# Moving the first tap of a short convolution from VectorE to ScalarE, with the running sum in a PSUM bank

### What is the reference?

```python
q, k, v, z_a, gate_b, gate_c, h_b, z_b, u, v_c, z_c, g = _split_cols(xn @ w_in)
conv_in = gate_c * h_b
...
def _causal_conv(prev, xc, w):           # depthwise, 3 taps, 512 channels
    t = xc.shape[1]
    xp = jnp.concatenate([prev, xc], axis=1)
    out = w[0] * xp[:, 0:t]
    for r in range(1, CONV_K):
        out = out + w[r] * xp[:, r:r + t]
    return out, xp[:, t:]
...
y_b = silu(z_b) * (gate_b * conv_out)    # then y_b @ w_out_b, gated, summed with A and C
```

### What does the change do?

The first tap leaves DVE: ACT computes `w0 * row` (an activation with a scale per partition) into the PSUM bank that held hb, after DVE has formed the product from it. DVE adds the second tap in place in that bank, and the third from the bank into the SBUF buffer co. Both of these now stand in DVE's gb step instead of its hb step. The bank of hb is held until the third tap (`co2`), and co is taken one step later.

```diff
                 def hb():
                     it["ps2"] = psum_dense.take()
-                    it["ps2"].until = ("ce", key)
-                    it["co"] = tmps.take()
-                    it["co"].until = ("pb", key)
+                    it["ps2"].until = ("co2", key)
                     do("b_hb", it)
 
                 def gb():
                     it["ps3"] = psum_dense.take()
                     it["ps3"].until = ("cg", key)
+                    it["co"] = tmps.take()
+                    it["co"].until = ("pb", key)
                     do("b_gb", it)
...
+        def taps_of(tl, ps):
+
+            n, c0 = tl.n_prompt, tl.c0
+            parts = [("P", ps[:, 0:n], [CE[:, c0 + r:c0 + r + n] for r in range(3)])]
+            if tl.sample:
+                parts.append(("S", ps[:, n:n + 128].rearrange("p (n t) -> p n t", t=TS), [CES[:, :, r:r + TS] for r in range(3)]))
+            return parts
...
+                elif what == "b_hb":                      # on ACT
+                    si, l, tl, c = it["si"], it["l"], it["tl"], it["c"]
+                    key = (si, l, "zb", tl.t, c)
+                    ps2, w0 = PSB[it["ps2"].index], CW[:, l * 12 + c:l * 12 + c + 1]
+                    if it["first"] and si > 0:
+                        q.wait_ge(*at("ce0", (si, l, c)))
+                    q.wait_ge(*at("ce", key))
+                    for x, out, rows in taps_of(tl, ps2):
+                        act.activation(out, rows[0], AF.Copy, scale=w0).then_inc(
+                            up("co", key + ("P",) if tl.sample and x == "P" else key), 1)
...
                 elif what == "b_hb":                      # on DVE, behind the product
-                    for x, out, rows in parts:
-                        dve.tensor_scalar(out, rows[0], wcol[0], None, op0=ALU.mult).then_inc(up("co", key + (x, 0)), 1)
-                    for x, out, rows in parts:
-                        q.wait_ge(*at("co", key + (x, 0)))
-                        dve.scalar_tensor_tensor(out, rows[1], wcol[1], out, op0=ALU.mult, op1=ALU.add).then_inc(up("co", key + (x, 1)), 1)
-                    for x, out, rows in parts:
-                        q.wait_ge(*at("co", key + (x, 1)))
-                        dve.scalar_tensor_tensor(out, rows[2], wcol[2], out, op0=ALU.mult, op1=ALU.add).then_inc(up("co", key + (x, 2)), 1)
...
                 elif what == "b_gb":                      # on DVE
+                    q.wait_ge(*at("co", key))
+                    for x, out, rows in taps_of(tl, ps2):
+                        dve.scalar_tensor_tensor(out, rows[1], wcol[1], out, op0=ALU.mult, op1=ALU.add).then_inc(up("co1", key + (x,)), 1)
+                    q.wait_ge(*free(it["co"]))
+                    for x, out, rows in taps_of(tl, ps2):
+                        to = co[:, n - 128:n].rearrange("p (n t) -> p n t", t=TS) if x == "S" else co[:, 0:tl.n_prompt]
+                        q.wait_ge(*at("co1", key + (x,)))
+                        dve.scalar_tensor_tensor(to, rows[2], wcol[2], out, op0=ALU.mult, op1=ALU.add).then_inc(
+                            up("co2", key + ("P",) if tl.sample and x == "P" else key), 1)
                     q.wait_ge(*at("ps", it["ps3"]))
-                    q.wait_ge(*at("co", key + ("S" if tl.sample else "P", 2)))
+                    q.wait_ge(*at("co2", key))
                     dve.tensor_tensor(co[:, 0:n], ps3[:, 0:n], co[:, 0:n], op=ALU.mult).then_inc(up("cg", key), 1)
```

More of the change, by code:

```diff
@@ L1201, in _ @@
                     n, c0, e = tl.n_prompt, tl.c0, it["before"]
-                    gc, co = TMPS[it["gc"].index], TMPS[it["co"].index]
-                    ps2 = PSB[it["ps2"].index]
-                    wcol = [CW[:, l * 12 + r * 4 + c:l * 12 + r * 4 + c + 1] for r in range(3)]
+                    gc, ps2 = TMPS[it["gc"].index], PSB[it["ps2"].index]
                     q.wait_ge(*at("d_wmt", (L - 1, False)))
@@ L1218, in _ @@
                                           gc[:, n:n + 128].rearrange("p (n t) -> p n t", t=TS), op=ALU.mult).then_inc(up("ce", key), 1)
[L1219 to L1225, removed]
@@ L1234, in _ @@
                     if tl.sample:
                         q.wait_ge(*prior("scout", l - 1))
+                        q.wait_ge(*at("ce", key))
                         dve.tensor_copy(SCO[:, c, :].rearrange("p (n r) -> p n r", r=2), CES[:, :, 8:10]).then_inc(up("c32", (l, c)), 1)
                 elif what == "b_gb":
-                    tl = it["tl"]
-                    key = (it["si"], it["l"], "zb", tl.t, it["c"])
-                    n, co, ps3 = tl.n, TMPS[it["co"].index], PSB[it["ps3"].index]
+                    si, l, tl, c = it["si"], it["l"], it["tl"], it["c"]
@@ new lines, in _ @@
+                    key = (si, l, "zb", tl.t, c)
+                    n, co = tl.n, TMPS[it["co"].index]
+                    ps2, ps3 = PSB[it["ps2"].index], PSB[it["ps3"].index]
+                    wcol = [CW[:, l * 12 + r * 4 + c:l * 12 + r * 4 + c + 1] for r in range(3)]
+                    q.wait_ge(*at("co", key))
+                    for x, out, rows in taps_of(tl, ps2):
+                        dve.scalar_tensor_tensor(out, rows[1], wcol[1], out, op0=ALU.mult, op1=ALU.add).then_inc(up("co1", key + (x,)), 1)
```

### What did one profiled run look like?

How to read it: one execution, slowest core, us unless ns; L and a number is a source line. 1 busy time by engine, 2 the same in 40 slices (tenths; PEclk the granted TensorE clock), 3 DMA queues, 4 the chain that set the end, 5 groups by cost and what they waited for, 6 DMA issues and landing times.

```text
span 3261.3 us, 55657 instructions; the slowest of 8 cores (3246.3 to 3261.3 us)
## 1 busy us (share of the span) xinstructions
PE 2918.0 (89%) x18119; PEld 1591.1 (49%) x18308; DVE 1595.6 (49%) x2799; ACT 1103.7 (34%) x2090; POOL 1248.9 (38%) x1296
## 2 busy tenths in 40 slices
PE   3899898998689989998999997689989998999899
PEld 1455565554345544554554453344545554554454
DVE  2734736444283266247326622473376248426733
ACT  3323424342333253243225321422342243225321
POOL 0632533434164335426433532253244325432532
PEclk8899999999799999999999998799999999999999
DMA  7454565788736344533633446425354443545342
GB/s 160 78 109 85 94 121 105 136 151 149 153 67 120 74 75 89 102 68 69 120 75 74 85 84 135 93 54 100 62 94 87 85 75 66 102 75 94 57 91 72
DMA packets 71606, 308.47 MB, mean 95 GB/s; under 512 B 17184, under 2 KB 28448, under 8 KB 42016
## 3 DMA queue, kind: packets, MB, share of 16 engines
q0 software_dynamic: 43968, 262.29, 44.9%
q1 hardware_dynamic: 27360, 42.61, 4.5%
HBM read 555.86 MB, written 19.15 MB: 176 GB/s over the span
## 4 chain that ended last, share of the span: by engine, by line
PE 76%; DVE 10%; issue 6%; ACT 2%; POOL 2%; DMA 2%; SPq 2%; DVEq 0%; POOLq 0%; ACTq 0%
PE ps L798 45%; PE ps L970 12%; PE ps L983 6%; PE ps L938 4%; PE ps L902 4%; DVE tmp L1227 3%; DVE xnT L1131 2%; POOL bt L1361 2%; DVE tmp L1119 1%; PE ps L861 1%; PE ps L892 1%; DVE tmp L1230 1%; DMA CW<-cw 1%; PE ps L809 1%; DVE tmp L1233 1%
## 5 line engine op out<-in xcount | busy, mean ns | idle before, releaser
L798 PE MATMUL ps<-xnT,ring 128*128 128x384 bf16 (+5 forms) x9833 | 1903.4, 341 | 127.9 <-DVE xnT L1131 71.5
L798 PEld LDWEIGHTS ps<-xnT,ring 128*128 128x128 bf16 x9888 | 934.8, 99 | 910.2 <-issue 221.6
L1294 DVE SCALAR_TENSOR_TENSOR tmp<-tmp,ps 128x384 f32<-128x384 f32 (+3 forms) x552 | 321.2, 583 | 839.1 <-ACT tmp L1101 566.0
L1101 ACT ACTIVATE tmp<-ps,BGH 128x384 f32<-128x384 f32 (+3 forms) x552 | 333.6, 604 | 826.7 <-PE ps L798 813.8
L1320 POOL DMA_DIRECT2D ring<-wp x240 | 136.5, 569 | 736.0 <-PE ps L826 374.7
L1361 POOL TENSOR_TENSOR bt<-PA,BIAS 128x512 bf16<-128x512 f32 x296 | 389.3, 1344 | 46.4 <-ACT PA L1056 45.5
L1419 POOL TENSOR_TENSOR tmp<-tmp 128x384 f32<-128x384 f32 (+3 forms) x184 | 193.3, 1051 | 518.0 <-DVE tmp L1294 517.8
L983 PE MATMUL ps<-MBR,ring 128*128 128x384 bf16 (+3 forms) x1456 | 277.2, 340 | 3.3 <-POOL MBR L1419 2.7
L1419 POOL TENSOR_TENSOR MBR<-tmp 128x384 bf16<-128x384 f32 (+3 forms) x184 | 194.3, 1056 | 202.1 <-DVE tmp L1294 198.7
L997 ACT ACTIVATE tmp<-ps 128x512 f32<-128x512 f32 (+3 forms) x200 | 99.3, 497 | 464.4 <-PE ps L798 456.2
L1056 ACT ACTIVATE PA<-ps 128x512 f32<-128x512 f32 x296 | 167.2, 596 | 231.4 <-POOL bt L1361 128.2
(11 more groups left out here) (107 smaller groups left out, 2571.4 us busy)
## 6 DMA issues: line engine op xcount, KB each, us to landing
ring<-wp POOLq DMA_DIRECT2D x132, 1024.0 KB, 8.8
ring<-wp POOLq DMA_DIRECT2D x96, 1152.0 KB, 10.0
xT<-xp SPq DMA_DIRECT2D x24, 256.0 KB, 12.1
ring<-wp POOLq DMA_DIRECT2D x12, 512.0 KB, 5.0
yp<-tmp SPq DMA_DIRECT2D x16, 256.0 KB, 6.4
sko<-ck SPq DMA_DIRECT2D x4, 960.0 KB, 15.9
svo<-cv SPq DMA_DIRECT2D x4, 960.0 KB, 21.5
xT<-xp SPq DMA_DIRECT2D x16, 192.0 KB, 15.4
```

The costliest lines, as they stand in the source:

```text
L798: mm = pe.matmul(out, w[:, k, c0:c0 + nc_], xnT[:, k, cols], start=(k == 0), stop=(k == NCH - 1))
L1101: act.activation(TMPS[tg.index][:, 0:tl.n], PSB[psg.index][:, 0:tl.n], AF.Tanh, bias=BGH[:, bcol:bcol + 1], scale=0.5).then_inc(up("tgh", ...
L1294: dve.scalar_tensor_tensor(tg[:, 0:n], tg[:, 0:n], 1.0, PSB[it["psa"].index][:, 0:n], op0=ALU.add, op1=ALU.mult).then_inc(up("tg", key), 1)
```

### How fast was the old version?

| what | value |
|---|---|
| time, median of 3 runs | 3260.27 us (3258.13 to 3264.99) |
| the profiled execution: its time, and its span on the slowest core | 3262.84 us, 3261.3 us |
| busy in the span: PE, DVE, ACT, POOL | 2918.0, 1595.6, 1103.7, 1248.9 us |
| mean granted PE clock, slowest core | 0.965 of full |
| 1200 to 1260 us (stage of branch B): PE, DVE, ACT, POOL busy of 60.00 us | 48.89, 53.25, 19.30, 40.01 us |
| the same three stretches of 20 us: granted PE clock | 0.97, 0.94, 0.91 |
| 1320 to 1400 us (gates): PE, DVE busy of 80.00 us; clock | 79.70, 22.22 us; 1.00 |
| first tap on DVE (L1227), prompt part: count, busy, mean | x92, 203.5 us, 2212 ns |

### Faster or slower?

The edit saved 5.3% of the run time.

The kernel takes 3089.73 us instead of 3259.56 us: a ratio of 0.9474, 95% interval 0.9456 to 0.9493, that is 170 us less. (All ratios here leave out executions in which one die ran at a visibly lower clock; times named for a single run are those of undisturbed executions.)

The account below looks back on a forecast made before the run. PE was taken to set the end almost everywhere, except in branch B's stage, where it waits with DVE behind the waits. About 85 us of waits plus some 20 us of clock gave 3260 - 105 = 3155 us, range 3110 to 3215.

Parts of the forecast that it names:

- DVE is behind both waits of PE: Branch B stage: DVE causes PE's waits for POOL's bias product (88.0 us) and for gb's bank (32.6 us).
- DVE loses some 270 us; taps 2 and 3 come to about 0.55 to 0.7 us: DVE's convolution taps: first taps leave, the others shorten from 1444 ns (384 columns); some 270 of DVE's 1595.6 us go.
- ACT gains about 65 us where it has room: Branch B stage: ACT takes about 108 operations of 0.6 us, 65 us, while busy 19.30 of 60 us.
- 203.5 us of relief: DVE in branch B: the change takes 203.5 us of first taps off it.
- Of the 120.6 us of the two waits about 85 go, the rest staying as POOL's own time: PE's waits for POOL's bias product and gb's bank, 120.6 us: about 85 go, the rest stays as POOL's own time.
- PE holds its clock better, worth 1 to 2 us in each of 12 layer steps, some 20 us: PE, waiting less, should hold its granted clock better: 1 to 2 us in each of 12 layer steps, some 20 us.
- ACT's in-order queue ties the engines together, 3290 us: Taps and exponentials block each other on ACT; 1.5 us lost in each of 92 tiles, near 3290 us; chance of slower 0.08.

### Why the prediction came out too high

The forecast was 3155 us with a range of 3110 to 3215; measured were 3089.73. The direction and the path were right, two sizes were too small.

The main cause of the measured gain: DVE's convolution taps no longer have all their tensors in SBUF, so they no longer wait for POOL. The run that isolates it kept all three taps on DVE, with the running sum in the PSUM bank; it took 0.944 (0.9304 to 0.9576) of the time of before, against 0.9474 for the whole change, and the new order of DVE's steps alone took 1.0008. From the other side, the kernel before with POOL's bias products left out showed the old taps at 486 ns instead of 3645 (first, 512 columns) and 618 instead of 1444 (second, 384 columns). In the kernel before itself, the 24 first taps of 512 columns that began inside a run of bias products took 3.73 to 5.07 us, and the 8 that began just ahead of one took 0.49 us. The Trainium skill says why in SBUF — State Buffer, Who interferes with whom: an operation of DVE with two SBUF inputs contends with a GpSimd instruction that reads SBUF, one in a 2-port mode, which `tensor_scalar` can enter, contends with GpSimd, both over a shared pair of ports, and one with at most one SBUF input outside these modes does not contend. The traces agree: 754 ns for the first tap into PSUM, beside the same POOL work.

Point by point:

- *DVE is behind both waits of PE.* Right. With five extra taps from PSUM on DVE (311 us in all) both waits came back, to 76.6 us for POOL's product and 97.3 us for gb's bank, and the kernel took 1.0169 of the time of before, with the taps themselves no longer held up by POOL and DVE as busy as before (1590.8 against 1595.6 us).
- *DVE loses some 270 us; taps 2 and 3 come to about 0.55 to 0.7 us.* Nearly right: 283.3 us, with 755 ns on 512 columns and 621 ns on 384.
- *ACT gains about 65 us where it has room.* It gained 48.0 us. But the forecast took this move as the source of 203.5 us of relief, and it was not: with the first tap on ACT and the sum in SBUF, the kernel took 0.9748 of the time of before, since the second tap then waited for POOL in its place (2243 instead of 955 ns on 512 columns). The relief came from where the running sum lies.
- *Of the 120.6 us of the two waits about 85 go, the rest staying as POOL's own time.* This is the first step that failed: it left 36 us to POOL's own time without a row that showed it. They fell to 12.4 us, so 108.2 went, and the same wait in the sample block's attention, 11.2 us that the sum had left out, went as well: 119.4 us. POOL's own time held PE for little: it was busy for 48.62 us of a stage of 72.32 and had stood idle behind DVE (20.0 us there, waiting for silu). In the stage of 57.94 us its 44.96 us still fit, and over the whole kernel PE's waits for the bias product came to 11.1 us.
- *PE holds its clock better, worth 1 to 2 us in each of 12 layer steps, some 20 us.* The second term that was too small. In the 12 stages of branch B PE's own work took 629.5 us instead of 677.4, 47.9 us less; an estimate from the granted clock of each stage before (busy time times the share that was missing) gives 41 us of it. In one of them PE had been idle for 12.0 of 72.3 us, and the granted clock was 0.95, a mean of its two levels (1.2 and 2.4 GHz); with 0.9 us idle of 57.9 it was 1.00, the higher level throughout, and PE's work shrank from 60.31 to 57.05 us. The profile before already showed more than 1 to 2 us: a clock of 0.97, 0.94 and 0.91 over three stretches of 20 us of one stage makes (0.03 + 0.06 + 0.09) x 20 = 3.6 us.
- The sum: the prediction had 85 + 20 = 105 us. In these 12 stages PE's idle time fell by 124.9 us and its own work by 47.9 us, together 172.8 us, as much as the two spans differ (172.3 us).
- *ACT's in-order queue ties the engines together, 3290 us.* Did not happen: over the whole kernel PE waited for ACT's exponentials once, for 1.6 us, and DVE waited only some 57 us in all for the first tap (28.4 + 24.2 + 4.7 for the three larger shapes), out of time in which it was idle anyway.

### What carries over to other kernels?

When an elementwise operation of DVE is much longer than another of its size, look in the timeline for a run of POOL beside it, and at where its operands lie: here an accumulator in a PSUM bank that was free at that moment took a chain of taps out of POOL's way without moving any work. Moving one operation to another engine can pass the collision on to the next operation that has its tensors in SBUF; here it gave less than half of the gain. When the engine behind a wait of PE has idle time of its own, ask what that engine waits for before leaving a part of the wait in place (here 119.4 of 131.8 us went), and add what PE's clock gives back, worked out from the stretch's granted clock.

### What did the runs show of the hardware beyond that?

- A tap could wait for more than one operation of POOL. In the kernel before one took 5.06 us beside four bias products in a row (4.94 us), in the kernel with the sum in SBUF one took 4.51 us and ended 0.56 us after such a run; others, of 384 columns, took 1.44 us in the middle of one, against 0.62 us alone. The Trainium skill (SBUF — State Buffer, Who interferes with whom) says that the loser is blocked for the other's whole instruction; here it was up to a run of four. What decides between the two was not tried.
- POOL pays as well, but less: the mean of its bias products fell from 1344 to 1269 ns, 21 us in all (389.3 to 368.3). A run of two products that began 0.19 us behind a first tap of 512 columns lasted 3.09 to 3.10 us beside the taps in SBUF; with all three taps on DVE and the sum in PSUM such a run lasted 2.49 to 2.50 us.
- Copies of a few elements collide too. The two-element copy of the conv state (CEb<-CE) had a mean of 186 ns before and 371 ns after (most still took 160 ns, one 4.69 us), and the 32-element copy of the sample rows (SCO<-CES) 168 ns before and 1015 ns after. The latter took 986 ns in the kernel with only the order changed, too: its new place, not the taps' form, brings it beside POOL.
